# A decoder trunk's pooling mixer: the pool products of one token slice are issued after the next slice's projections

## The diff under test

The pool product and its two multiplies are put into closures, `tail_mm` and `tail_stt`. A slice's `tail_mm` is issued after the projections of the next slice of the same call, and its `tail_stt` after that slice's VectorE chain. The last slice's tail is issued at the end of the call. `pooled` alternates between its own tile and `xbq`, which elsewhere only takes the unused output of a Square. Silu of z is written to `big` as bf16, not to a buffer of `S`, and the multiply reads it there and writes over it, so that a slice takes six buffers of `S` and not eight.

```diff
@@ -253,7 +253,7 @@
     junk = xbq[:].rearrange("p a b -> p (a b)")
     JK = [("xbq", 0), ("xbq", 1)]
 
-    state = {"bank": 0, "stg": 0, "S": 0, "pt": 0, "ssi": 0, "xs": 0, "ysl": 0}
+    state = {"bank": 0, "stg": 0, "S": 0, "pt": 0, "ssi": 0, "xs": 0, "ysl": 0, "pbi": 0}
 
     def nbank():
         b = state["bank"] % 8
@@ -404,10 +404,36 @@
 
     def l0_group_a(g, gs, slices, first_real):
         w = 2 << g
+        pend = None
+        pbufs = [(pooled, "pooled"), (xbq, "xbq")]
+
+        def make_tail(t0, n, pb, pkey):
+            banks = []
+
+            def tail_mm():
+                for oc in range(2):
+                    b = nbank()
+                    banks.append(b)
+                    for kc in range(2):
+                        o = (g % 2) * 512 + kc * 256 + oc * 128
+                        mm(ps[b][:, 0:n], wpool[:, g // 2, o:o + 128], pb[:, kc, 0:n], kc == 0, kc == 1,
+                           [("wpool", g // 2), (pkey, 0), (pkey, 1)], [("ps", b)])
+
+            def tail_stt():
+                for oc in range(2):
+                    c = 2 * g + oc
+                    b = banks[oc]
+                    stt(big[:, c, t0:t0 + n], ps[b][:, 0:n], col(C_PS + c), big[:, c, t0:t0 + n], ALU.mult, ALU.mult,
+                        [("ps", b), "cst", ("big", c, t0 // 512)], [("big", c, t0 // 512)])
+            return tail_mm, tail_stt
+
         for sl, (t0, n, sts) in enumerate(slices):
+            pb, pkey = pbufs[state["pbi"] % 2]
+            state["pbi"] += 1
             bu = [proj(gs, 0, t0, n, sts), proj(gs, 1, t0, n, sts)]
             bz = [proj(gs, 2, t0, n, sts), proj(gs, 3, t0, n, sts)]
-            zs = []
+            if pend is not None:
+                pend[0]()
             for i in range(2):
                 c = 2 * g + i
                 ub, ta, tb = nS(), nS(), nS()
@@ -420,7 +446,6 @@
                 dst = ta
                 while (1 << lvl) <= w:
                     sh = 1 << (lvl - 1)
-                    lo = 16 - (16 - (1 << lvl)) if (1 << lvl) < 16 else 16
                     lo = (1 << lvl)
                     tt("vector", S[:, dst, lo:16 + n], S[:, src, lo:16 + n], S[:, src, lo - sh:16 + n - sh], ALU.add,
                        [("S", src)], [("S", dst)])
@@ -430,20 +455,14 @@
                 if first_real and sl == 0:
                     tt("vector", S[:, src, 16:32], S[:, src, 16:32], pcorr[:, g * 16:(g + 1) * 16], ALU.mult,
                        [("S", src), "pcorr"], [("S", src)])
-                stt(pooled[:, i, 0:n], S[:, src, 16:16 + n], 1.0 / w, S[:, ub, 16:16 + n], ALU.mult, ALU.subtract,
-                    [("S", src), ("S", ub)], [("pooled", i)])
-                z = nS()
-                act(S[:, z, 0:n], ps[bz[i]][:, 0:n], AF.Silu, [("ps", bz[i])], [("S", z)])
-                zs.append(z)
-            for oc in range(2):
-                c = 2 * g + oc
-                b = nbank()
-                for kc in range(2):
-                    o = (g % 2) * 512 + kc * 256 + oc * 128
-                    mm(ps[b][:, 0:n], wpool[:, g // 2, o:o + 128], pooled[:, kc, 0:n], kc == 0, kc == 1,
-                       [("wpool", g // 2), ("pooled", 0), ("pooled", 1)], [("ps", b)])
-                stt(big[:, c, t0:t0 + n], ps[b][:, 0:n], col(C_PS + c), S[:, zs[oc], 0:n], ALU.mult, ALU.mult,
-                    [("ps", b), "cst", ("S", zs[oc])], [("big", c, t0 // 512)])
+                stt(pb[:, i, 0:n], S[:, src, 16:16 + n], 1.0 / w, S[:, ub, 16:16 + n], ALU.mult, ALU.subtract,
+                    [("S", src), ("S", ub)], [(pkey, i)])
+                act(big[:, c, t0:t0 + n], ps[bz[i]][:, 0:n], AF.Silu, [("ps", bz[i])], [("big", c, t0 // 512)])
+            if pend is not None:
+                pend[1]()
+            pend = make_tail(t0, n, pb, pkey)
+        pend[0]()
+        pend[1]()
 
     def l0_group_b(j, gs, slices):
         for sl, (t0, n, sts) in enumerate(slices):
```

## The program it belongs to

```python
proj = y @ w_in                      # u_a, gate_b, gate_c, h_c, z
pooled = causal_multiscale_pool(u_a) # window_sum / count - u, window 2 << g
a = einsum("bsgc,gcd->bsgd", pooled, w_pool).reshape(b, s, POOL_WIDTH) * pool_scale
cu = gate_c * h_c
bo = gate_b * (conv_w[2] * cu + conv_w[1] * shift_right(cu, 1) + conv_w[0] * shift_right(cu, 2))
out = concatenate([a, bo], axis=-1) * silu(z)
return out @ w_out                   # added to h; layer 1 is windowed attention
```

## The kernel as it stood

| | before |
|---|---|
| median of 3 runs | 2259.15 us (2257.15 to 2374.13) |
| the profiled execution: own time | 2264.16 us |
| its span, on the slowest core (core 3) | 2262.5 us (the cores: 2236.8 to 2262.5) |
| TensorE matmuls busy | 1699.1 us, 75% |
| VectorE busy | 934.4 us, 41% |
| ScalarE busy | 711.6 us, 31% |
| chain of work that ended last, TensorE's share | 60% |
| the same, VectorE and DMA | 12% each |
| granted TensorE clock, mean of core 3 | 0.885 of full speed |

### Its profile

How to read it: one execution, slowest core, us unless ns; L and a number is a source line. 1 busy time by engine, 2 the same in 40 slices (tenths; PEclk the granted TensorE clock), 3 DMA queues, 4 the chain that set the end, 5 groups by cost and what they waited for, 6 DMA issues and landing times.

```text
span 2262.5 us, 30094 instructions; the slowest of 8 cores (2236.8 to 2262.5 us)
## 1 busy us (share of the span) xinstructions
PE 1699.1 (75%) x8856; PEld 790.0 (35%) x8856; DVE 934.4 (41%) x1586; ACT 711.6 (31%) x1106; POOL 502.5 (22%) x773
## 2 busy tenths in 40 slices
PE   1155488995479478999498489996798488996796
PEld 0142233442234233444244234443343233443342
DVE  1122444434415454434525454434534444435344
ACT  2332312232245422222244412222253422232252
POOL 2333012142511111223401111132401111233201
PEclk8577699998789799999799699998799699998898
DMA  8995612201422422210203421200302412201201
GB/s 252 294 276 171 195 47 71 88 34 64 154 98 75 153 71 65 67 43 24 86 20 103 158 57 56 75 24 27 102 29 94 153 52 65 75 6 33 96 29 47
DMA packets 85183, 205.35 MB, mean 91 GB/s; under 512 B 12160, under 2 KB 12320, under 8 KB 84896
## 3 DMA queue, kind: packets, MB, share of 16 engines
q1 hardware_dynamic: 70880, 160.68, 23.5%
q0 software_dynamic: 11808, 40.38, 4.5%
q10 hardware_dynamic: 2336, 2.37, 0.4%
HBM read 158.28 MB, written 40.37 MB: 88 GB/s over the span
## 4 chain that ended last, share of the span: by engine, by line
PE 60%; DVE 12%; DMA 12%; issue 6%; ACT 5%; POOL 3%; SPq 1%; DVEq 0%; ACTq 0%; POOLq 0%
PE ps L272 58%; DVE S L289 5%; DMA S<-S 4%; DMA stg<-wie 3%; PE ps L276 2%; DMA stg<-woe 1%; DMA h<-x_ext 1%; DVE big L289 1%; DVE S L292 1%; DVE pooled L292 1%; SPq L85 1%; DVE yT L289 1%; DVE S L299 1%; ACT ybuf L286 1%; ACT S L286 1%
## 5 line engine op out<-in xcount | busy, mean ns | idle before, releaser
L272 PE MATMUL ps<-yT,wg 128*128 128x512 bf16 (+1 forms) x4552 | 1017.8, 388 | 129.4 <-DVE S L292 109.1
L272 PEld LDWEIGHTS ps<-yT,wg 128*128 128x128 bf16 x4552 | 463.3, 102 | 678.0 <-issue 215.4
L272 PE MATMUL ps<-wout,big 128*128 128x512 bf16 x1568 | 362.9, 390 | 50.9 <-DVE small L289 24.0
L272 PEld LDWEIGHTS ps<-wout,big 128*128 128x128 bf16 x1568 | 153.5, 100 | 236.8 <-issue 73.9
L289 DVE TENSOR_TENSOR S<-S 128x526 f32<-128x526 f32 (+6 forms) x216 | 144.5, 669 | 201.6 <-ACT S L303 185.9
L303 ACT COPY S<-ps 128x512 f32<-128x512 f32 (+1 forms) x144 | 80.9, 562 | 400.7 <-PE ps L272 354.9
L289 DVE TENSOR_TENSOR S<-ps,S 128x512 f32<-128x512 f32 (+1 forms) x144 | 95.3, 662 | 255.4 <-ACT S L303 190.8
L289 DVE TENSOR_TENSOR h<-ps,h 128x512 f32<-128x512 f32 x130 | 89.9, 692 | 228.2 <-PE ps L272 227.8
L272 PE MATMUL ps<-pooled,wpool 128*128 128x512 bf16 (+1 forms) x144 | 43.9, 438 | 183.9 <-DVE pooled L292 183.9
L276 PE MATMUL ps<-identb,ybuf 128*128 128x128 bf16 x536 | 55.7, 267 | 141.0 <-ACT ybuf L286 138.7
L286 ACT ACTIVATE PT<-ps 128x512 bf16<-128x512 f32 x256 | 141.3, 600 | 15.3 <-PE ps L272 10.7
(11 more groups left out here) (63 smaller groups left out, 1289.8 us busy)
## 6 DMA issues: line engine op xcount, KB each, us to landing
wg<-wscr SPq DMA_DIRECT2D x248, 256.0 KB, 2.6
stg<-wie SPq DMA_DIRECT2D x48, 512.0 KB, 6.7
wout<-wscr SPq DMA_DIRECT2D x88, 256.0 KB, 8.6
h<-x_ext SPq DMA_DIRECT2D x34, 512.0 KB, 3.9
wscr<-wg POOLq DMA_DIRECT2D x66, 256.0 KB, 6.1
out<-h POOLq DMA_DIRECT2D x32, 512.0 KB, 3.0
stg<-wio SPq DMA_DIRECT2D x18, 512.0 KB, 4.8
stg<-woe SPq DMA_DIRECT2D x16, 512.0 KB, 6.3
```

Of the source, the lines that this page charges most:

```text
L272: P.op("tensor", lambda e: e.matmul(out=out, lhsT=lhsT, rhs=rhs, start=start, stop=stop), reads, writes)
```

## Measured

Faster: a run takes 3.1% less time than it did.

The kernel after takes 2188.21 us (median of 8 runs, 2185.13 to 2192.0) against 2258.87 us before (8 runs); the ratio is 0.969, 95% interval 0.968 to 0.970. It is some 70 us faster. Two of the eight runs before, and a few in the experiments, were in a slower state in which the cores of one die show a lower granted clock; the medians include them, which moves none by more than 2 us, and the ratios leave them out.

The account below looks back on a forecast made before the run. TensorE was taken to bound layer 0, stopping only for `pooled`; 55 us of removed waits plus 10 to 13 us from fewer lower-clock returns led to 2195 us, range 2176 to 2224.

Parts of the forecast that it names:

- only 87 us of the 183.9 us of waits could be reached: TensorE's waits for `pooled` in layer 0: four full tiles make 87 us; the halo's other 97 us was expected to stay.
- The waits by group: Full tiles, pool groups 3 to 0: about 3.9, 4.4, 3.2 and 2.2 us removed, 13.7 us per tile, 55 us over four.
- the second wait: Second slice's pool product: wait stays, shortened about 1 us, except in group 3, estimated at 4.7 us against 3.73 us before.
- The clock: TensorE after long waits: two lower-clock returns fewer per tile, some 1.6 us each with the projections behind, add 10 to 13 us.
- The sum of 65 to 68 us: Whole gain forecast in the four full tiles: 55 us of removed waits plus 10 to 13 us from the clock.
- The way to a slower end: First slice's multiplies delay the next group's VectorE work: 16 pairs at about 1.5 us, about 2283 us; chance of slower 0.04.

## Review

### Why the prediction was right

The kernel got some 70 us faster (2258.87 to 2188.21 us) because the order of issue changed on two engines, so that TensorE no longer stands idle after the first of the two slices that each pool group takes from a tile. On one core (core 3), the four full tiles lost 70.4 us between the first projection and the last pool product: 54.3 us of waits, 13.5 us of matmuls below full rate, and 2.6 us of the stops themselves.

- The forecast held TensorE to be the bound there, and its wait for `pooled`, the window sums that VectorE writes, to be what can be had. That was right. With everything of the change but the order (two tiles for `pooled`, Silu straight into `big`, fewer scratch buffers) the kernel took 2256.23 us, 0.15% less than before.
- That only 87 us of the 183.9 us of waits could be reached was right. The waits of the four full tiles went from 87.7 to 33.4 us, and those of the halo, which has one slice and waits for weights, from 96.2 to 94.4 us.
- The waits by group: the forecast was that the first slice's wait goes in every group, and that 3.9, 4.4, 3.2 and 2.2 us go per tile in groups 3, 2, 1 and 0, together 13.7 us or 55 us over four tiles. In the third tile it is 8.62 - 4.91 = 3.7 us, 6.27 - 2.02 = 4.25 us, 4.24 - 1.21 = 3.0 us and 2.62 - 0.34 = 2.3 us; 54.3 us over four. In group 3 the second wait grew, as forecast, to 4.91 us (4.7 us estimated, 3.73 us before), because the four-level window sum keeps VectorE busy for 7.9 us per slice, and a slice's 32 projections take 6.9 us.
- The clock was given 10 to 13 us, for two returns at the lower clock fewer per tile, and that size was right: the part of the 13.5 us that lies behind the tile's first projections is 11.0 us on core 3, and 9.4 to 11.6 us on the six cores whose matmuls are all on record. The forecast counted pool products that ran slowly. But the clock also falls just behind a product that still ran fast: 96 projections took 22.57 us instead of 20.88 us after four products in 1.02 us. Extra matmuls in the waits of the kernel before, which release no product earlier, raised the granted clock of a tile from 0.95 to 0.99 and gained 15 us by themselves, so that it is the clock is shown and not only inferred.
- The sum of 65 to 68 us left out two terms that helped. Each stop of TensorE costs 0.16 us beyond the idle time, 2.6 us for 16 of them, and could have been counted. The first projections of the tiles ran faster by 2.5 us on core 3, which the change does not explain, since on three other cores they ran slower; that is luck.
- The Trainium skill, page TensorE: Matmul & The Clock Gate, section HAM oscillation, describes the like with waits for DMA: the wait between two bursts of matmuls throttles the array's clock, and the next burst starts slow, there in every turn of the loop. The trace agrees for some waits: four products and the next start take 1.66 us after a wait of 4.91 us, and 0.86 us after one of 0.34 us, about the two to one of the two clock levels, 1.2 and 2.4 GHz. It does not for all: with the tail put back in place, they took 0.86 us after a wait of 3.68 us.
- The way to a slower end was put as the first slice's two multiplies holding up the next group's VectorE work, some 1.5 us per pair of slices, for about 2283 us. In the third tile they cost nothing: VectorE is idle for 2.89 to 5.50 us between the last of them and the next group's first operation. But it was the right place to look. With the two multiplies ahead of the second chain, not behind it, the kernel took 2285.69 us, 1.2% slower than before, since VectorE then stands until the first product is done and starts its second chain late; the waits of a tile are 26.4 us, not 21.75 us. So TensorE's new order gains nothing without VectorE's.
- The second tile for `pooled` was taken for granted in the sum. With one tile the kernel took 2236.63 us, some 47 us more than the change: VectorE must wait for TensorE to read it, and the four second waits of the third tile grow from 8.5 to 15.0 us, with more slow clock.

### What to carry to other kernels

A delayed consumer must be delayed on every engine that takes part: move the matmuls behind the next slice's projections, the operation that reads their result behind the next slice's chain, and give the tile between them a second buffer. Leaving out the second of these made this kernel slower than before, and leaving out the third lost more than half of the gain. Count the waits that have other work to stand behind (here 16 of 36), and expect more than them where TensorE's clock falls in the waits (here 11 us on top of 54.3 us).

### What was not expected of the hardware

The length of one wait does not tell whether the granted clock falls. With the tail in place and two tiles, a wait of 3.68 us was followed by four products in 1.02 us, while one of 3.33 us in the same tile was followed by products in 1.71 us, and with one pooled tile a wait of 2.71 us by products in 1.87 us. Filling waits of 3 to 5 us down to pieces of 0.70 to 1.87 us raised the granted clock of the stretch from 0.95 to 0.99, and matmuls whose results were thrown away made the kernel 0.7% faster.
